# Gate tiles read back in groups of eight, with four slots each for U and V tiles

**Trace summary.** How to read it: one execution, slowest core, us unless ns; L and a number is a source line. 1 busy time by engine, 2 the same in 40 slices (tenths; PEclk the granted TensorE clock), 3 DMA queues, 4 the chain that set the end, 5 groups by cost and what they waited for, 6 DMA issues and landing times.

```text
span 2905.5 us, 25959 instructions
## 1 busy us (share of the span) xinstructions
PE 2531.5 (87%) x8445; PEld 1306.3 (45%) x8445; DVE 2150.8 (74%) x4681; ACT 481.2 (17%) x951; POOL 1565.0 (54%) x1320
## 2 busy tenths in 40 slices
PE   5999976779877879678799999998999999999984
PEld 3445733335423336344455555544444545444442
DVE  6024787887678847878778998877677777777779
ACT  2021123332222311344400000000001000000000
POOL 1000154358264658567656666665665666666653
PEclk9999988999989989889899999999999999999997
DMA  6124566689688799999999999999999999999996
GB/s 230 58 94 138 194 212 239 217 307 369 249 312 282 288 355 394 333 378 378 380 379 401 402 401 400 400 400 395 403 393 395 404 395 403 400 397 403 391 408 232
DMA packets 306678, 959.52 MB, mean 330 GB/s; under 512 B 28656, under 2 KB 83696, under 8 KB 305008
## 3 DMA queue, kind: packets, MB, share of 16 engines
q0 software_dynamic: 185472, 675.37, 60.7%
q1 hardware_dynamic: 114912, 246.44, 23.3%
q10 hardware_dynamic: 6160, 36.05, 3.1%
HBM read 920.00 MB, written 37.75 MB: 330 GB/s over the span
## 4 chain that ended last, share of the span: by engine, by line
DMA 31%; PE 22%; DVE 20%; POOL 16%; issue 7%; ACT 3%; SPq 0%; DVEq 0%; ACTq 0%
POOL arena L907 16%; DMA arena<-in_peer_v,arena 16%; DMA arena<-in_peer_u,arena 12%; PE bank L1321 8%; DVE arena L597 5%; PE bank L1192 5%; DVE arena L681 3%; DMA arena<-in_w_out 2%; PE bank L1274 2%; PE bank L1344 2%; PE bank L1328 1%; PE bank L1205 1%; PE bank L1240 1%; DVE arena L538 1%; DVE arena L530 1%
## 5 line engine op out<-in xcount | busy, mean ns | idle before, releaser
L907 POOL DMA_INDIRECT arena<-in_peer_u,arena x640 | 803.5, 1255 | 759.3 <-DVE arena L597 369.8
L907 POOL DMA_INDIRECT arena<-in_peer_v,arena x640 | 747.7, 1168 | 409.7 <-DVE arena L681 171.7
L597 DVE SCALAR_TENSOR_TENSOR arena<-arena 128x1024 f32<-128x1024 f32 x640 | 768.5, 1223 | 179.1 <-DMA arena<-in_peer_u,arena 174.3
L1423 PE MATMUL bank<-arena 128*128 128x512 f32 x1536 | 705.0, 610 | 67.4 <-DVE arena L765 65.8
L1415 PE MATMUL bank<-arena 128*128 128x384 f32 x2048 | 681.2, 486 | 1.2 <-ACT arena L1133 1.2
L681 DVE SCALAR_TENSOR_TENSOR arena<-arena 128x1024 f32<-128x1024 f32 x384 | 492.7, 1283 | 156.1 <-DMA arena<-in_peer_v,arena 137.1
L1415 PEld LDWEIGHTS bank<-arena 128*128 128x128 f32 x2048 | 389.0, 190 | 299.1 <-issue 59.8
L1423 PEld LDWEIGHTS bank<-arena 128*128 128x128 f32 x1536 | 296.5, 195 | 434.5 <-issue 410.5
L1142 ACT ACTIVATE arena<-bank 128x384 f32<-128x384 f32 x128 | 62.7, 490 | 1245.8 <-PE bank L1415 901.6
L1344 PE MATMUL bank<-arena 128*32 128x512 f32 x1024 | 188.9, 647 | 66.6 <-DMA arena<-in_peer_v,arena 66.3
L1321 PE MATMUL bank<-arena 128*128 128x384 f32 (+1 forms) x768 | 229.7, 453 | 2.4 <-issue 2.4
(11 more groups left out here) (142 smaller groups left out, 1900.5 us busy)
## 6 DMA issues: line engine op xcount, KB each, us to landing
arena<-in_u_tiles SPq DMA_DIRECT2D x128, 512.0 KB, 22.6
arena<-in_peer_v SPq DMA_DIRECT2D x128, 512.0 KB, 20.1
arena<-in_w_out SPq DMA_DIRECT2D x64, 512.0 KB, 4.5
arena<-in_wq_chunks SPq DMA_DIRECT2D x48, 512.0 KB, 6.8
gates_scratch<-arena ACTq DMA_DIRECT2D x12, 2048.0 KB, 10.4
arena<-gates_scratch SPq DMA_DIRECT2D x32, 768.0 KB, 20.7
arena<-in_w_in_chunks SPq DMA_DIRECT2D x24, 512.0 KB, 3.3
arena<-in_peer_u,arena POOLq DMA_INDIRECT x640, 12.8
```

What stands on the lines that cost most here:

```text
L597: dve.scalar_tensor_tensor(row, row, 1.0, x1_row(b), ALU.mult, ALU.mult, accum_out=into).then_inc(u_free, 1)
L907: pool.indirect_dma_start(g_rows[:, slot, :], None, table, bass.IndirectOffsetOnAxis(ap=indices, axis=0)).then_inc(g_loaded[slot], 16)
L1423: mm = pe.matmul(bank[:, 2 + o, :], act_ring[:, j % ACT_RING, cols(o // 2)], vt_ring[:, j % VT_RING, cols(o % 2, HALF)], start=(j == 0), s ...
```

**Starting point.**

- median of 3 runs: 2902.41 us
- profiled execution, time / span: 2907.29 / 2905.5 us
- granted TensorE clock, mean: 0.948
- TensorE busy: 2531.5 us, 87%
- VectorE busy: 2150.8 us, 74%
- GpSimd busy: 1565.0 us, 54%
- DMA traffic: 959.52 MB, mean 330 GB/s
- packets, and those under 2 KB: 306678, 83696

**Task.**

```python
q = (xt @ w_query).reshape(T, PEER_HEADS, 2, PEER_HALF_DIM)
scores = jnp.einsum('thpc,pnc->thpn', q, sub_keys)
...                                  # top 16 of each half, 256 candidates, top 16 of them
gate = jax.nn.softmax(best_s, axis=-1)
...
u_sel = u_table[idx]
hid = jnp.einsum('td,thkd->thk', xb, u_sel)
act = jax.nn.gelu(hid, approximate=False) * g
v_sel = v_table[idx]
return jnp.einsum('thk,thkd->td', act, v_sel)
```

**Change tried.** Gate tiles are read back eight at a time: 16 loads of 1.5 MB, each contiguous piece 8 x 32 floats (1 KB), in place of 32 loads of 768 KB with 512 B pieces. The two gate slots grow from 6 KB to 12 KB per partition, so the rings of U and V tiles go from five and six slots to four each, and the regions are laid out anew. The waits follow from the constants: U tile j waits for hidden tile j-4, V tile j for output tile j-4, and gate group k for the product of tile 8k-9, the last of group k-2.

```diff
 UT_EARLY = 3
-UT_RING = 5
-VT_RING = 6
+UT_RING = 4
+VT_RING = 4
 ACT_RING = 8
-TILE_GROUP = 4
+TILE_GROUP = 8
...
-        vt_ring = region(32, VT_RING * D)...
-        ut_ring = [region(166 + 4 * k if k < UT_EARLY else 56 + 4 * (k - UT_EARLY), D)...
+        vt_ring = region(44, VT_RING * D)...
+        ut_ring = [region(166 + 4 * k if k < UT_EARLY else 60 + 4 * (k - UT_EARLY), D)...
...
-        g_ring = region(148, 2 * TILE_GROUP * DT).rearrange("p (s b q t) -> p s b q t", s=2, b=STAGES, q=TILE_GROUP)
+        g_ring = [region(kib, TILE_GROUP * DT).rearrange("p (b q t) -> p b q t", b=STAGES, q=TILE_GROUP) for kib in (148, 32)]
...
-                                  g_ring[:, j // TILE_GROUP % 2, :, j % TILE_GROUP, :], ALU.mult).then_inc(act_made, 1)
+                                  g_ring[j // TILE_GROUP % 2][:, :, j % TILE_GROUP, :], ALU.mult).then_inc(act_made, 1)
...
                 need(sync, act_made, TILE_GROUP * (k - 1))
-                sync.dma_start(g_ring[:, k % 2].rearrange("p b q t -> p b (q t)"),
+                sync.dma_start(g_ring[k % 2].rearrange("p b q t -> p b (q t)"),
                                g_dram[:, :, TILE_GROUP * k:TILE_GROUP * (k + 1), :]...
```

More of the change, by code:

```diff
@@ L201, in layer_kernel @@
         pick_rows = region(152, 3 * DT).rearrange("p (r t) -> p r t", r=3)
-        vt_ring = region(32, VT_RING * D).rearrange("p (s d) -> p s d", s=VT_RING)
-        ut_ring = [region(166 + 4 * k if k < UT_EARLY else 56 + 4 * (k - UT_EARLY), D).rearrange("p (c e) -> p c e", c=DCH) for k in range(UT_RING)]
+        vt_ring = region(44, VT_RING * D).rearrange("p (s d) -> p s d", s=VT_RING)
+        ut_ring = [region(166 + 4 * k if k < UT_EARLY else 60 + 4 * (k - UT_EARLY), D).rearrange("p (c e) -> p c e", c=DCH) for k in range(UT_RING)]
         gelu_ring = region(178, 2 * DT).rearrange("p (s t) -> p s t", s=2)
         act_ring = region(136, ACT_RING * DT).rearrange("p (s t) -> p s t", s=ACT_RING)
-        g_ring = region(148, 2 * TILE_GROUP * DT).rearrange("p (s b q t) -> p s b q t", s=2, b=STAGES, q=TILE_GROUP)
+        g_ring = [region(kib, TILE_GROUP * DT).rearrange("p (b q t) -> p b q t", b=STAGES, q=TILE_GROUP) for kib in (148, 32)]
         ln2_rows = region(124, 2 * D).rearrange("p (r d) -> p r d", r=2)
```

**Estimate beforehand.** It took TensorE, VectorE and DMA as all close to full in the dense tile loop. Stalls and clock of 30 us, less 15 for cheaper pieces and about 5 for smoother traffic, gave 2912 us, range 2880 to 2955.

**After the run.** Change in run time: +1.2%.

The changed kernel takes 2935.08 us (median, 2929.84 to 2943.99) against 2901.89 us before (here the median of four runs): ratio 1.0117, 95% interval 1.0097 to 1.0138, so about 33 us slower, a small change but clear of the noise. The profiled executions have spans of 2928.0 and 2905.5 us.

The account below looks back on a forecast made before the run.

Parts of the forecast that it names:

- U tile behind the gate load: Dense tile loop: U tile 8k lands 26 to 28 us after issue, wanted after 21.7; TensorE stalls about 5 us per eight tiles.
- What the stalls cost before the rest of the loop has slack: First 400 to 450 us of the tile loop, TensorE without slack: five stalls show, 30 us in all with clock dips.
- Clock behind each stall: TensorE in the tile loop: the clock dip behind each of the five visible stalls adds about 1 us.
- What was to come back: Tile loop savings set against the stalls: 15 us from cheaper gate load pieces, about 5 us from smoother traffic.
- cheaper gate pieces: DMA-bound part of the loop: half as many gate pieces return 1 to 1.5% of some 900 us, 10 to 15 us.
- smoother traffic: Tile loop: the gate load no longer waits for its slot on SyncE, tile loads bunch less, returning about 5 us.
- TensorE's slack: Tile loop where TensorE already has slack, 5% of 900 us, 45 us: the U tile stalls there are hidden.
- The way to the other side: Tile loop: U tiles land within 21.7 us, only cheaper pieces and smoother gathers show, 2882 us; chance of faster 0.32.
- The estimate of 23 us: Gate loads in the tile loop: a 1.5 MB load of as many pieces takes some 23 us, against 20.8 for 768 KB.

**Why the prediction was right about the side and the stall, and two thirds short on the size.**

**The main cause.** The kernel is 33 us slower because a ring of four V slots shortens the lead of the U tile loads. SyncE issues U tile j+1 only after the wait of V tile j, so the short V ring holds back the U tiles too: they are issued two tiles, some 20 us, ahead of need. The one that counts stands behind a gate load. Before the change it had a lead of 27.0 us (there the gate load's own wait for its slot set the lead) and landed after 23.1, in time every time. With the change it has 19.7 us and lands after 26.7 (medians). So its lead shrinks by 7.3 us with the V ring, and behind the larger gate load its time to landing grows by 3.6 us. TensorE waits 15 times for U tiles, 97.8 us in all, where it did not wait for them before. A fifth V slot in the changed kernel cuts these waits to 5.1 us and the time from 2935.1 to 2892.5 us; a fifth U slot leaves 93.8 us of them and 2929.9 us; moving the U tile in front of the gate load, with nothing else changed, gives 2890.0 us. The short rings without the larger groups, put into the kernel before, take 2942.9 us, as much as the full change within its uncertainty.

**U tile behind the gate load: right, and a little worse than forecast.** It was estimated to land after 26 to 28 us against a lead of 21.7 us; 26.7 us against 19.7 was seen. The lead was taken from TensorE's average of 10.8 us a tile, which has the slow clock behind its waits in it; undisturbed, a tile takes 10.3. A stall of 5 us in each of 16 groups, 80 us, was expected. As the first two gate loads go out before the loop has settled, there were 14 such stalls, of 6.6 us on average, and one of 5.0 us for a tile behind other loads. The 22.7 us from which the estimate set out are the median of all U tiles of the kernel before, most of them queued in bunches; that those behind a gate load took about as long, 23.1 us, is luck. The Trainium skill, page "DMA: Bandwidth & Descriptors", section "Two DMAs through the same engine are not ordered", says that descriptors within one queue of one DMA engine start in order. The times to landing in the trace agree: the U tile that opens a group lands after 9.0 us (median) when issued just ahead of the gate load and after 26.7 us when issued just behind it.

**What the stalls cost before the rest of the loop has slack: right.** For the first 400 to 450 us, where TensorE was 99% busy, 30 us were forecast, 25 of stalls and 5 of clock. The first 42 tiles, 428 us, became 30.6 us longer: TensorE's waits there rose from 5.0 to 28.2 us, and its matmuls took 8.6 us more.

**Clock behind each stall: too small, and made good by luck.** About 1 us each was put down for five visible stalls. Over the 15 stalls it is 2.0 us on average; behind the one of 6.90 us it is 7.66 us instead of 5.32 for the first 16 matmuls, at a granted clock of 0.71. But the waits for VectorE's product had cost clock as well: the group of matmuls that stood behind them took 705.0 us before and 681.5 after. The sum of matmul busy time so grows by 6.7 us only, close to the 5 us in the forecast.

**What was to come back: this is the step that failed.** The forecast took off 15 us for cheaper gate pieces in the DMA-bound part and some 5 us for smoother traffic, and let all the stalls there vanish in TensorE's slack, and so came to 2912 us. The 1 to 1.5% of 900 us behind the 15 us (9 to 13.5 us) came from no row. Measured, the 85 tiles of that part take 14.0 us more. TensorE's waits there go from 62.9 to 75.1 us: the slack does hide most of the 11 stalls in it, by an exchange (while TensorE stands still, VectorE catches up, and the waits for its product are gone), but 12 us are left over, and nothing is won besides. Set against the short rings with the small gate loads (2942.9 us), the larger groups are worth 7.8 us in the changed kernel (2935.1), and even that is not clear of the noise.

The profile suggests why. Before, VectorE waited 260.4 us for gathered rows in the loop. After, it waits 19.6 us for them and 253.4 us for the GELU, and so for TensorE, and the rate falls from 398 to 387 GB/s. Cheaper transfers bring little where rows are no longer what is missing; this is argued from the waits, not tested by itself. With a fifth V slot, the waits for U tiles all but gone and gate groups of eight kept, VectorE waits for rows again (246.1 us), the rate is 403 GB/s from 1500 to 2850 us and the kernel is 11 us faster than before (2892.5 against 2903.6 us). That gain is of the size predicted, but needs the lead that the change took away. How much of it the larger pieces bring, and how much the loads that no longer bunch, was not separated.

That the total missed by only 23 us is in part luck too. The loop alone became 38.1 us longer in the profiled executions; 15.6 us of that were made good outside it (9.7 us by its earlier start, 5.9 behind its last matmul), which was not forecast and which no run explains.

**The way to the other side.** Faster was thought possible if U tiles landed within 21.7 us once loads stopped bunching. Most now do: the median is 9.4 us, from 22.7. The median says nothing about the tile behind the gate load, at 26.7 us. The one after it takes 22.0 us as well, and is in time only because TensorE has just stood still; with the stall removed by the exchange of the two loads, it is waited for in 13 groups of 14, mostly for 1.2 to 3.3 us.

**What to carry to other kernels.**

When several rings are refilled by one queue in a fixed order, the lead of a load is set by whichever wait up to it in the queue ends last, and that need not be the wait for its own slot: here a slot given to V cured the waits for U, and a slot given to U cured next to nothing. Before shortening a ring, take the tile behind the largest transfer, not the median one, and compare its time to landing with its own lead; the other tiles' lead can be far longer (41.4 us here, against 27.0). Then look whether exchanging two issues in the queue costs less than a slot. Before a saving on a saturated resource is put into a sum, ask whether the change leaves it the thing that the engines wait for.

**What the runs showed of the hardware.**

Alongside a full stream of gathers, time to landing goes more by the number of pieces than by bytes: 1,536 pieces of 1 KB (1.5 MB) took 24.6 us in the changed kernel, and 1,536 pieces of 512 B (768 KB) took 21.7 us with the same rings and 20.8 us in the kernel before, while a V tile of 512 KB in 128 pieces of 4 KB took 6.9 us. Twice the bytes cost 3 us. The estimate of 23 us was close.

What a wait costs TensorE beyond itself is not in proportion to its length. Behind a wait of 6.90 us the next 16 matmuls took 7.66 us, at a granted clock of 0.71; behind the 3.08 us wait of the run with the U tile in front they took 5.43 us, and its windows show a clock of 1.00:

```profile
2148.70:2154.00 5.30, 5.30 (x17) 3.18 (x18) 2.94 (x5) 0.00 (x0) 2.13 (x3) 1.00 1.02 408
```

In the changed kernel the 16 matmuls behind its 15 waits took 110.1 us together against 15 x 5.32 = 79.8, which is 30 us, and just what the busy time of that group gained (711.4 - 681.2 = 30.2). With the U tile in front, 11 of the 13 waits are followed by 16 matmuls in 5.43 us; only behind the 14.8 us wait and one of 3.15 us did they take 7.1 us. So a few short waits cost less than their length would suggest.
